# Hybrid decoder block: merge gates in the tile's own pairs, four gate buffers, and another order of first requests

## The diff under test

It does six things: (1) gates of tile n are computed during the pairs of tile n, in four `sgb` buffers, and the product is written over the gate (`tmb` goes away); (2) the first requests of pass B come in another order, with one semaphore each for `wgb` and `wout`; (3) the compression mask has 128 rows instead of 127; (4) in pass A the norm `xn` comes ahead of the transposes `rot` of the tile before; (5) six more blocks of `w_up` are loaded during pass B; (6) pass F asks for x of tiles 0 and 1 at once.

```diff
@@ make_consts
-    c["c_cmask"] = np.ascontiguousarray(cm.reshape(127, 16 * 128)).astype(bf)
+    c["c_cmask"] = np.zeros((128, 16 * 128), bf)
+    c["c_cmask"][0:127] = cm.reshape(127, 16 * 128).astype(bf)
@@ pass_a
             fill += [("key", t, 0), ("val", t, 0), ("val", t, 1)]
+            new = project(t + 1) if 1 <= t < NTL - 1 else []
+            if new:
+                fill += [("xn", t + 1, 0), ("xn", t + 1, 1)]
             if t >= 1:
                 fill += [("rot", t - 1, 1)]
             fill += [("key", t, 1)]
-            new = project(t + 1) if 1 <= t < NTL - 1 else []
-            if new:
-                fill += [("xn", t + 1, 0), ("xn", t + 1, 1)]
@@ b_order
+        def gates(n):
+            gb = []
+            for cc in range(0, 8, 2):
+                prev = [("merge", n - 1, cc)] if n else []
+                gb += group(("gb", n, cc), 2, 0.87, prev, "ACT", ("gbev", n, cc), 0.6)
+            return gb
         def epilogue(n):
...
-            gb = []
-            for cc in range(0, 8, 2):
-                prev = [("noev", n, cc - 4)] if cc >= 4 else []
-                gb += group(("gb", n, cc), 2, 0.87, prev, "ACT", ("gbev", n, cc), 0.6)
...
-            return [gb, e]
+            return [e]
...
-            begin, end = prologue(n + 1) if n + 1 < NTL else [], epilogue(n - 1) if n else []
+            begin, end = prologue(n + 1) if n + 1 < NTL else [], [gates(n)] + (epilogue(n - 1) if n else [])
...
+            if n == NTL - 1:
+                waiting.append((("ldn", n), "SP", 0.0, [("q", n, 1, 1)]))
+                waiting.append((("ldk", n), "SP", 0.0, [("A",) + p for p in self.pairs[n]]))
@@ pass_b
-        sgb = [self.sb(f"sgb{i}", [128, 2 * TT], F32) for i in range(2)]
-        tmb = [self.sb(f"tmb{i}", [128, 2 * TT], F32) for i in range(2)]
+        sgb = [self.sb(f"sgb{i}", [128, 2 * TT], F32) for i in range(4)]
@@ pass_b, pe_body
-            pe.wait_ge(s_zero, 1)
@@ pass_b, act_body (gbev)
-                    act.wait_ge(s_gd, gd[at_noi[m - 2]] if m > 2 else 0)
-                    eng.activation(out=sgb[(m - 1) % 2][:], ...)
+                    if n >= 1:
+                        act.wait_ge(s_mer, mgi[("merge", n - 1, lab[2])])
+                    eng.activation(out=sgb[lab[2] // 2][:], ...)
@@ pass_b, dve_body
             for bb in range(2):
                 for g in range(2):
-                    eng.memset(QTs[bb][g][(64, 0)[g]:(96, 64)[g], :, :], 0.0)
+                    ins = eng.memset(QTs[bb][g][(64, 0)[g]:(96, 64)[g], :, :], 0.0)
+                ins.then_inc(s_zero, 1)
             for k in range(2):
-                ins = eng.memset(SELB[k][:], 0.0)
-            ins.then_inc(s_zero, 1)
+                eng.memset(SELB[k][:], 0.0)
...
-                    dve.wait_ge(s_mer, m - 2)
-                    eng.scalar_tensor_tensor(out=tmb[(m - 1) % 2][:], in0=sgb[(gbi[("gbev", n, cc)] - 1) % 2][:], ...)
+                    eng.scalar_tensor_tensor(out=sgb[cc // 2][:], in0=sgb[cc // 2][:], ...)
@@ pass_b, sp_body
             halves(hTs[0], self.hT_scr, 0, s_h[0])
-            eng.dma_start(out=cmask[0:127, :], in_=self.cd["c_cmask"]).then_inc(s_c, 16)
+            load_keys(1, 0, KWT, 3)
+            load_keys(1, 1, KWT, 3)
+            load_values(1, VW1, self.vw_scr)
             sp.wait_ge(s_zero, 1)
             positions(0)
+            eng.dma_start(out=cmask[:], in_=self.cd["c_cmask"]).then_inc(s_c, 16)
             for dst, src in ((impB, "c_impB"), (caus, "c_caus"), (far, "c_far")):
                 eng.dma_start(out=dst[:], in_=self.cd[src]).then_inc(s_c, 16)
+            halves(hTs[1], self.hT_scr, 1, s_h[1])
+            sp.wait_ge(s_zero, 2)
+            positions(1)
+            load_keys(1, 0, KST, 2)
+            load_keys(1, 1, KST, 2)
+            load_values(1, VS1, self.vs_scr)
             for s in (1, 0):
-                for g in range(2):
-                    load_keys(s, g, KWT, 3)
-                    load_keys(s, g, KST, 2)
-                load_values(s, VW1, self.vw_scr)
-                load_values(s, VS1, self.vs_scr)
+                if s == 0:
+                    eng.dma_start(out=wgb[:].rearrange("p k n -> p (k n)"), in_=self.wgb_scr).then_inc(s_wgb, 16)
+                    for g in range(2):
+                        load_keys(s, g, KWT, 3)
+                        load_keys(s, g, KST, 2)
+                    load_values(s, VW1, self.vw_scr)
+                    load_values(s, VS1, self.vs_scr)
...
-            halves(hTs[1], self.hT_scr, 1, s_h[1])
-            eng.dma_start(out=wgb[:].rearrange("p k n -> p (k n)"), in_=self.wgb_scr).then_inc(s_wb, 16)
-            eng.dma_start(out=wout[:].rearrange("p k n -> p (k n)"), in_=self.wout_scr).then_inc(s_wb, 16)
+            eng.dma_start(out=wout[:].rearrange("p k n -> p (k n)"), in_=self.wout_scr).then_inc(s_wout, 16)
...
+                elif kind == "ldn":
+                    sp.wait_ge(s_gen, ge[("q", n, 1)])
+                    for f in (12, 13):
+                        eng.dma_start(out=self.wups[f], in_=self.wup_scr[f]).then_inc(self.s_wf[f], 16)
+                elif kind == "ldk":
+                    sp.wait_ge(s_sc, last_pair[n])
+                    for f in range(8, 12):
+                        eng.dma_start(out=self.wups[f], in_=self.wup_scr[f]).then_inc(self.s_wf[f], 16)
@@ pass_f, sp_body
-            for k in range(2):
+            for k in range(4):
                 eng.dma_start(out=xt[k][:], in_=self.x1_scr[k * 128:(k + 1) * 128, :]).then_inc(s_x[k], 16)
...
-            for fc in range(8, NFC):
+            for fc in range(14, NFC):
                 eng.dma_start(out=wups[fc], in_=self.wup_scr[fc]).then_inc(self.s_wf[fc], 16)
...
-                if kind == "sq" and t >= 1:
+                if kind == "sq" and t >= 2:
```

More of the change, by code:

```diff
@@ L1122, in pass_b @@
         cti = ordinals(order, "c_top")
-        noi = ordinals(order, "noev")
         mgi = ordinals(order, "merge")
         nsi = ordinals(order, "nso")
-        gbi = ordinals(order, "gbev")
-        at_noi = {v: k for k, v in noi.items()}
         last_pair = {n: max(pi[("A",) + p] for p in self.pairs[n]) for n in range(NTL)}
@@ L1134, in pass_b @@
         s_x = [self.sem(f"a_x{i}") for i in range(2)]
-        s_m, s_wb = self.sem("a_m"), self.sem("a_wb")
+        s_m, s_wgb, s_wout = self.sem("a_m"), self.sem("a_wgb"), self.sem("a_wout")
         s_ks = [self.sem(f"a_ks{i}") for i in range(NSEQ)]
@@ L1186, in pe_body @@
                     bank = gen_bank(g_id)
-                    pe.wait_ge(s_wb, 16)
+                    pe.wait_ge(s_wgb, 16)
                     for kc in range(8):
@@ L1266, in pe_body @@
                     bank = gen_bank(g_id)
-                    pe.wait_ge(s_wb, 32)
+                    pe.wait_ge(s_wout, 16)
                     pe.wait_ge(s_mer, mgi[("merge", n, 6)])
@@ L1297, in act_body @@
                 elif kind == "gbev":
-                    src, m = ("gb",) + lab[1:], gbi[lab]
+                    src = ("gb",) + lab[1:]
                     act.wait_ge(s_gen, ge[src])
-                    act.wait_ge(s_gd, gd[at_noi[m - 2]] if m > 2 else 0)
-                    eng.activation(out=sgb[(m - 1) % 2][:], in_=gen[(gs[src] - 1) % 3][:, :], func=AF.Tanh, scale=0.5).then_inc(s_ga, 1)
+                    if n >= 1:
+                        act.wait_ge(s_mer, mgi[("merge", n - 1, lab[2])])
+                    eng.activation(out=sgb[lab[2] // 2][:], in_=gen[(gs[src] - 1) % 3][:, :], func=AF.Tanh, scale=0.5).then_inc(s_ga, 1)
                 elif kind == "X":
@@ L1415, in dve_body @@
                     cc = lab[2]
-                    src, m = ("no", n, cc), noi[lab]
+                    src = ("no", n, cc)
                     dve.wait_ge(s_gen, ge[src])
                     dve.wait_ge(s_ga, ga[("gbev", n, cc)])
-                    dve.wait_ge(s_mer, m - 2)
-                    eng.scalar_tensor_tensor(out=tmb[(m - 1) % 2][:], in0=sgb[(gbi[("gbev", n, cc)] - 1) % 2][:], scalar=1.0, in1=gen[(gs[src] - 1) % 3][:, :],
+                    eng.scalar_tensor_tensor(out=sgb[cc // 2][:], in0=sgb[cc // 2][:], scalar=1.0, in1=gen[(gs[src] - 1) % 3][:, :],
                                              op0=ALU.add, op1=ALU.mult).then_inc(s_gd, 1)
@@ L1455, in pool_body @@
                     cc = lab[2]
-                    m = noi[("noev", n, cc)]
                     pool.wait_ge(s_gd, gd[("noev", n, cc)])
                     pool.wait_ge(s_m, 32 * (n + 1))
-                    eng.tensor_tensor(out=maT[:, cc:cc + 2, :], in0=tmb[(m - 1) % 2][:].rearrange("p (a n) -> p a n", a=2), in1=maT[:, cc:cc + 2, :], op=ALU.add).then_inc(s_mer, 1)
+                    eng.tensor_tensor(out=maT[:, cc:cc + 2, :], in0=sgb[cc // 2][:].rearrange("p (a n) -> p a n", a=2), in1=maT[:, cc:cc + 2, :], op=ALU.add).then_inc(s_mer, 1)
         def sp_body(eng):
@@ L1526, in sp_body @@
                     halves(hTs[n % 3], self.hT_scr, n, s_h[n % 3])
-                elif kind == "ldq" and n >= 1:
```

(4 more changed lines are left out.)

## The computation

```python
h    = rmsnorm(x, norm_mix)
P    = h @ w_in          # q/k/v/gate of retention; q, three K/V pairs, branch gates; ga, gb
y_a  = retention(rq, rk, rv, rg) @ w_ret_o
y_b  = nsa(nq, kcr, vcr, ks, vs, kw, vw, gates) @ w_nsa_o   # compressed + top-8 blocks + window
x    = x + (sigmoid(ga) * y_a + sigmoid(gb) * y_b) @ w_out
x    = x + conv_ffn(rmsnorm(x, norm_ffn))                   # gelu(conv3(a)) * b, then w_down
out  = rmsnorm(x, norm_final)
```

## Where the time went without the edit

| what | value |
|---|---|
| profiled execution, its time | 2614.02 us |
| its span (core 2, the slowest) | 2612.5 us |
| spans of the 8 cores | 2597.4 to 2612.5 us |
| TensorE busy | 2410.7 us, 92% |
| VectorE, ScalarE, GpSimd busy | 54%, 52%, 15% |
| moved by DMA | 203.47 MB, mean 78 GB/s |
| pass A, pass B, pass F (by their first instructions) | 0 to 861 us, 861 to 1641 us, 1641 us to the end |

### Its profile

One profiled execution on the slowest core, in us unless ns is written; L12 is line 12 of the kernel. 1 busy time (PEld: TensorE's weight loads), 2 busy tenths in 40 slices (PEclk: granted clock), 3 DMA queues, 4 the chain that ended last, 5 costly groups with the idle time before them and its releaser, 6 DMA issues. The chain is left out here.

```text
span 2612.5 us, 61378 instructions; the slowest of 8 cores (2597.4 to 2612.5 us)
## 1 busy us (share of the span) xinstructions
PE 2410.7 (92%) x21248; PEld 1772.4 (68%) x21248; DVE 1407.9 (54%) x3173; ACT 1356.8 (52%) x3180; POOL 389.6 (15%) x541
## 2 busy tenths in 40 slices
PE   5799999999999389999999998599999999999998
PEld 3576776776777256666666666477777777777776
DVE  1344544544544356576667664366555666666555
ACT  2344444444443176777777775355444555554444
POOL 2111211211100012222223232000000000000000
PEclk9899999999999689999999999799999999999999
DMA  9885685595415523223232312700000011000000
GB/s 166 119 112 94 82 110 97 79 121 88 78 55 142 127 83 91 74 83 115 58 91 58 91 50 82 267 34 33 34 33 33 34 51 48 34 33 34 33 34 34
DMA packets 227727, 203.47 MB, mean 78 GB/s; under 512 B 133697, under 2 KB 195265, under 8 KB 226400
## 3 DMA queue, kind: packets, MB, share of 16 engines
q1 hardware_dynamic: 153616, 161.66, 20.7%
q0 software_dynamic: 73808, 37.87, 14.2%
HBM read 180.70 MB, written 82.35 MB: 101 GB/s over the span
## 5 line engine op out<-in xcount | busy, mean ns | idle before, releaser
L1307 ACT ACTIVATE s_pe<-psf 128x512 bf16<-128x512 f32 x824 | 441.1, 602 | 151.5 <-PE psf L1230 91.7
L1664 PE MATMUL psf<-s_wdn,s_uT 128*128 128x512 bf16 x1408 | 311.4, 379 | 0.0
L1664 PEld LDWEIGHTS psf<-s_wdn,s_uT 128*128 128x128 bf16 x1408 | 136.5, 98 | 155.6
L427 PE MATMUL psf<-s_AR,s_hTA 128*128 128x512 bf16 x1024 | 233.3, 379 | 0.0
L1737 DVE SCALAR_TENSOR_TENSOR s_t<-psf,s_cw,s_t 128x256 f32<-128x256 f32 x352 | 169.6, 482 | 107.1 <-ACT s_t L1695 103.1
L1652 PE MATMUL psf<-s_hTF,s_AR 128*128 128x256 bf16 x1536 | 200.7, 274 | 14.0 <-DVE s_uT L1745 12.7
L1702 ACT ACTIVATE s_ge<-s_t,s_cb 128x256 f32<-128x256 f32 x352 | 178.8, 508 | 55.2 <-DVE s_t L1738 53.2
L1656 PE MATMUL psf<-s_hTF,s_AR 128*128 128x256 bf16 x1536 | 200.5, 274 | 0.0
L1738 DVE SCALAR_TENSOR_TENSOR s_t<-psf,s_cw,s_t 128x256 f32<-128x256 f32 x352 | 170.3, 484 | 38.2 <-DVE s_t L1737 1.8
L1692 ACT COPY psf<-s_halo 128x2 f32<-128x2 f32 x308 | 50.2, 163 | 260.7 <-PE psf L1652 258.4
L1652 PEld LDWEIGHTS psf<-s_hTF,s_AR 128*128 128x128 bf16 x1536 | 150.8, 98 | 35.6 <-issue 14.5
(11 more groups left out here) (177 smaller groups left out, 4565.1 us busy)
## 6 DMA issues: line engine op xcount, KB each, us to landing
s_xt<-x SPq DMA_DIRECT2D x64, 512.0 KB, 5.2
x_scr<-s_xt SPq DMA_DIRECT2D x32, 512.0 KB, 4.4
s_xt<-x_scr SPq DMA_DIRECT2D x32, 512.0 KB, 5.6
out<-s_osb SPq DMA_DIRECT2D x32, 512.0 KB, 3.0
wup_scr<-w_up POOLq DMA_DIRECT2D x16, 704.0 KB, 18.8
hT_scr<-s_hTA SPq DMA_DIRECT2D x16, 512.0 KB, 13.8
ma_scr<-s_maT SPq DMA_DIRECT2D x16, 512.0 KB, 10.6
s_hTB<-hT_scr SPq DMA_DIRECT2D x32, 256.0 KB, 4.0
```

What stands on the lines that cost most here:

```text
L427: ins = eng.matmul(bank[:, :], lhsT=hTs[b][:, kc, cs], rhs=wr[:, kc, col:col + 512], start=(kc == 0), stop=(kc == 7))
L1307: eng.activation(out=pe_[(p - 1) % 7][:], in_=scb[(p - 1) % 3][:, :], func=AF.Exp, scale=0.125).then_inc(s_exp, 1)
L1664: ins = eng.matmul(pd[:, :], lhsT=uT[:, fc, sub * 128:(sub + 1) * 128], rhs=wdn[:, fc, half * 512:(half + 1) * 512], start=(fc == 0), stop ...
```

## Timing with the edit

Run time stayed within half a per cent, up by 0.26%.

| | before | after |
|---|---|---|
| median of 13 runs | 2616.75 us | 2625.57 us |
| ratio after/before | | 1.0026, 95% interval 1.0017 to 1.0036 |
| profiled execution, its time | 2614.02 us | 2620.66 us |
| span of the slowest core | 2612.5 us (core 2) | 2619.1 us (core 7) |
| spans of the 8 cores | 2597.4 to 2612.5 us | 2596.5 to 2619.1 us |

The change made the kernel slower by 0.26%. One of the 13 runs before and three after fell into a slow state, in which some cores run at a lower clock; the medians are of all 13 runs, the ratio is of the fast ones alone. The four stretches are cut in each core's trace at the first memset of pass B on GpSimd, at the first exponential of a pair on ScalarE and at the first request of pass F. In the mean of the 8 cores they moved by +16.4, -26.5, +23.4 and -12.4 us.

A forecast was written before the change was run, and what follows sets the result against it. TensorE was taken to bound all three stages (retention, attention, FFN), except at stage starts and one wait per tile of pass A. The sum was 2616.3 - 28 - 11 + 7 = 2584 us, range 2570 to 2600.

The forecast's parts named there:

- Gates, "0": Pass B: gate products leave the tail and fill small gaps; the tail waits more for nso, less for merges: 0 us.
- Pass A, "+7": Pass A: the 2.39 us wait for xn becomes about 3.4 us at the output projection, ending 0.5 us later; 14 tiles, +7 us.
- Start of pass B, "-28": Start of pass B: first score waits only for query evictions, -17; second tile's hT and position waits go, -15; wgb +4: -28 us.
- Start of pass F, "-11": Start of pass F: x of tile 1 asked for first, -13, clock about -1; 1 MB more ahead of g_ffn, +3: -11 us.
- The way to the other side: Slower kernel, chance 0.03: roT eviction costs pass A over 3 us in each of 14 tiles, +42 against -39, giving 2619 us.

## Review

### Why the prediction was wrong

The forecast was 2584 us, 1.2% faster; the kernel came out 0.26% slower. The main cause: moving the gates into their own tile put the loads of hT (the transposed input of a tile, 256 KB twice) ahead of the position rows (four requests of 4 KB that the compression scores need) in SyncE's queue. TensorE then waited for positions 9 to 12 times a core, 29.1 us in the mean, where it had not waited before. With only the queue turned round, positions ahead of hT and all else kept, the kernel took 2590.89 us (ratio 0.9922 to the kernel before), and with the gates alone put back 2587.16 us (0.9904). The second cause is the order of pass A, 17 us: with the norms alone put back the kernel took 2602.85 us (0.9966). Without both it takes 2569.99 us (0.9842). So the gain was there and was eaten by two reorderings.

- *Gates, "0".* This is the step that failed. The prediction put the move of the gates at nothing. It weighed TensorE's work in the tail and in the gaps, and not what the gates hold: the buffer of hT. When that comes free earlier, a transfer starts earlier, in a queue that works in order, ahead of something that is wanted sooner. From its first pair to its end pass B went from 722.2 to 745.6 us; with the gates back, or with the queue turned round, it takes 720.1 us. The scores also come earlier in the tile, after about 11 pairs instead of 15 to 24. In one tile of core 7 the score came 10.1 us behind the first request of its positions before the change and waited for nothing; after it, the positions were there 7.1 us behind their first request, and TensorE had waited 4.69 us for them. That later scores would have hidden the delay is argued from this, since no run had late scores behind an early hT.
- *Pass A, "+7"* (two early norms make the eviction of roT late, so that the output projection waits about 3.4 us and ends 0.5 us later, in 14 tiles). Right in direction and in its mechanism (a wait of 3.19 us in most tiles of the first half, 2.9 to 5.2 us over all), but the term was mis-sized: +16.4 us. The waits on VectorE grew by 11.2 us, 0.8 us a tile (from 37.6 to 48.8 us from 100 us on, mean of 8 cores). The other part was left out: the clock. The granted clock fell behind 5.0 of 14 of these waits before and behind 8.9 after, in the mean of the cores, and most falls cost 1.5 to 1.7 us (16 matmuls 3.25 for 1.91 us, 8 transposes 0.98 for 0.61 us), which makes some 6.5 us more. Together that is 17.7 us, 1.3 more than the stretch shows; this rest was not traced.
- *Start of pass B, "-28"* (the positions no longer behind the mask, -17; the second tile's hT and positions no longer waited for, -15; the late gate weights `wgb`, +4). Right. The end of A to the first pair went from 55.7 to 29.2 us. The wait for the second positions, 6 us of the sum, lies behind the first pair; with both reorderings undone that next stretch is 3.8 us shorter than before, so that the start gave about 30 us. `wgb` is waited for 0.9 to 4.0 us, 2.6 in the mean. The mechanism was right too: with the mask alone on 128 rows the first score comes when the query evictions are done and the kernel takes 2600.53 us (0.9939). The Trainium skill, page "DMA: Bandwidth & Descriptors", section "Why a DMA increments its semaphore by 16 and not by 1", says that a transfer goes to the largest number of engines, at most 16, that divides the slowest dimension of both its sides, and that 127 partitions go to one. The trace agrees: a DMA share of 0.07 while the mask loads.
- *Start of pass F, "-11"* (x of tile 1 no longer behind w_down, -14 with its clock; 1 MB more ahead of g_ffn, +3). Right: 971.2 to 958.8 us. The wait of 12.73 us behind w_down is gone, and the first norm, which needs g_ffn, comes 2.6 us later behind the first request in the mean of the cores. The six blocks of w_up loaded earlier were given no term, and no run tells what they are worth.
- *The way to the other side* was named as roT's eviction costing over 3 us in each of 14 tiles. It costs about 1.2 us a tile; what turned the result was not in the list of rivals.

In the profiled executions the means of the 8 cores add up to +0.9 us (16.4 - 26.5 + 23.4 - 12.4). The time is that of the slowest core, and the cores spread more, 23 us instead of 15, in part because the waits for positions differ from core to core (24.0 to 36.0 us; the two cores that wait longest also have the longest pass B). This profiled execution is one of the quicker ones: over the ten executions after the change that the ratio counts the mean of the cores is 2606 to 2620 us, against 2607 in the profiled one before. With both reorderings undone the cores spread over 5 us in the profiled execution and over 8 to 13 us in the three others; with the queue alone turned round they still spread over 18 to 20 us, so that these waits do not explain all of the spread.

### What to carry to other kernels

When a change ends the use of a buffer earlier, look at which transfer waits for that buffer and where it now stands in its queue: a prefetch that is not urgent must be kept behind the small requests that the next step needs, by an explicit order if the order is computed. An operation moved ahead of others on a helper engine is paid by the first thing behind it that TensorE needs; price such a wait with the clock that may fall behind it, not with its length alone. And load a table that small requests stand behind with a number of rows that spreads over the DMA engines, even if a row is padding: 128 rows instead of 127 were worth 0.6% here.

### What the runs showed of the hardware

TensorE's clock fell at waits as short as 2.38 us, and longer waits did not always bring it down: it fell behind 40 of 112 waits of 2.4 to 2.7 us in pass A before the change, and behind 71 of 112 after it, when most were 2.9 to 5.2 us long. Within one kernel the length did not decide: on core 7 before, 32 matmuls took 5.32 us behind one wait of 2.38 us and 3.66 us behind another, and a wait of 2.73 us brought no fall. So more of the longer waits went with a fall, and what decides for a single one is not shown. Behind a fall the granted clock was about half for most of 3 us (0.56 in the stretch shown, where 1.00 is 2.4 GHz and 0.50 is 1.2 GHz), and most falls cost 1.5 to 1.7 us. The Trainium skill, page "TensorE: Matmul & The Clock Gate", section "HAM oscillation — how this bites in real kernels", describes a kernel in which a wait ahead of every group of matmuls makes every group begin slowly; the position waits of pass B (4.69 us, then 0.51 granted from 1141.4 to 1144.6 us) agree, and pass A agrees in part, since some groups began at full speed.

Small requests were not cheap to issue behind others: four of 4 KB took 9.42 us behind a transfer on one engine and up to 5.6 us behind the two loads of hT (256 KB each, in pieces of 256 bytes). Behind neither they took 2.7 to 2.9 us in most tiles.
